# Toeplitz strips stored shifted and loaded once per tile, mixer outputs stored by ScalarE

### What does this kernel compute?

```python
def s5_mixer(x, lam_re, lam_im, log_dt, b_re, b_im, c_re, c_im, d_skip, w_glu, b_glu, h0_f, h0_b):
    u = xf.reshape(bsz, seq_len, N_SSM_GROUPS, SSM_GROUP)
    h_f = ssm_scan(u, lam_f, bb_f, h0_f, False)     # h[t] = lam_bar * h[t-1] + b_bar u[t]
    h_b = ssm_scan(u, lam_b, bb_b, h0_b, True)
    y = (einsum("ghp,blgp->blgh", c_f, h_f) + einsum("ghp,blgp->blgh", c_b, h_b)).real
    y = gelu(y.reshape(bsz, seq_len, D_SSM) + d_skip * xf)
    y = y * sigmoid(y @ w_glu + b_glu)

def trunk_layer(x, mod, h0_f, h0_b, p):
    h = rmsnorm(x, g_pre_mix) * (1.0 + scale_m) + shift_m
    u_a, v_a, u_b = split(h @ w_in)
    y_a = chunk_mlp_mixer(u_a, v_a, ...)            # 128x128 position mixing, 8 heads
    y_b, hf, hb = s5_mixer(u_b, ...)
    mix = concat([rmsnorm(y_a), rmsnorm(y_b)]) @ w_out
    x = x + gate_m * rmsnorm(mix, g_post_mix)
    f = square(relu((rmsnorm(x, g_pre_ffn) * (1 + scale_f) + shift_f) @ w_ff1)) @ w_ff2
    return x + gate_f * rmsnorm(f, g_post_ffn), hf, hb
```

### What does the change do?

Strips are now written eight times, each time shifted by 16 values, so that DRAM holds the finished Toeplitz rows (kt, 8 tiles x 128 rows x 2 KB). A strip store was four transfers per tile, one for each quarter w, with rows of 480 bytes; it is now eight, one for each w and a, each with 16 x 8 pieces of 256 bytes. The load of a tile was eight transfers of 256-byte pieces and is now one with rows of 2 KB. The four ymix stores of a pair are no longer issued by SyncE two to three slots later but by ScalarE, directly after the pair's two gelu evictions, once these are written.

```diff
--- before.py
+++ after.py
@@ -89,7 +89,7 @@
     rec1_d = scratch("rec1", [32, 128, 772])
     rec2_d = scratch("rec2", [32, 128, 864], BF16)
     ub_d = scratch("ub", [2, 128, 2048], BF16)
-    kst_d = scratch("kst", [64, 16, 240], BF16)
+    kt_d = scratch("kt", [8, 8, 16, 8, 128], BF16)
     y_d = scratch("ymix", [2, 8, 128, 1024])
     rows_d = scratch("rows", [2, 2, 2048])
 
@@ -394,8 +394,11 @@
         dv = C("s_dve")
         e.wait_ge(dv.sem, dv["strip", gt])
         for w in range(4):
-            dst = kst_d[8 * gt:8 * gt + 8].rearrange("(a w) h n -> w h a n", w=4)[w]
-            C("st_k%d" % (gt % 2), 16).inc(e.dma_start(out=dst, in_=STRP[gt % 2][32 * w:32 * w + 16, :, :]), gt)
+            for a in range(2):
+                strip = STRP[gt % 2][32 * w:32 * w + 16, a, :]
+                src = bass.AP(tensor=strip.tensor, offset=strip.offset, ap=[list(strip.ap[0]), [16, 8], [1, 128]])
+                dst = kt_d[gt][::-1, :, 4 * a + w, :].rearrange("i h m -> h i m")
+                C("st_k%d" % (gt % 2), 16).inc(e.dma_start(out=dst, in_=src), gt)
 
     def piece(e, i):
 
@@ -906,9 +909,8 @@
         def toeplitz(gt):
             if gt >= 2:
                 e.wait_ge(pe_.sem, pe_["y", 4 * gt - 5])
-            for i in range(8):
-                src = kst_d[8 * gt:8 * gt + 8, :, 16 * (7 - i):16 * (7 - i) + 128].rearrange("g h m -> h g m")
-                C("ld_kt%d" % (gt % 2), 16).inc(e.dma_start(out=KTB[gt % 2][16 * i:16 * i + 16, :, :], in_=src), gt)
+            C("ld_kt%d" % (gt % 2), 16).inc(e.dma_start(out=KTB[gt % 2].rearrange("p g m -> p (g m)"),
+                                                        in_=kt_d[gt].rearrange("i h g m -> (i h) (g m)")), gt)
 
         def shuffle(gt):
 
@@ -925,16 +927,6 @@
             src = ub_d[gt % 2].rearrange("(g h) (j x) -> j h g x", g=8, j=8)
             for j in range(8):
                 C("sh%d" % (gt % 2), 16).inc(e.dma_start(out=U2[gt % 2][16 * j:16 * j + 16, :, :], in_=src[j]), gt)
-
-        def store_y(P):
-            e.wait_ge(ac.sem, ac["y", P, 1])
-            gt, p = divmod(P, 4)
-            for g2 in range(2):
-                for u in range(2):
-                    gl = 2 * p + g2
-                    dst = y_d[u, gt, 16 * gl:16 * gl + 16, :].rearrange("h (j c) -> j h c", j=8)
-                    src = Y2[P % 2][:, g2, u * 128:(u + 1) * 128]
-                    C("st_y2_%d" % (P % 2), 16).inc(e.dma_start(out=dst, in_=src), P)
 
         def head_load(h):
 
@@ -960,8 +952,6 @@
                 rec1(s // 2 + 2)
             if s % 2 == 1 and 7 <= s and (s - 7) // 2 + 3 < 32:
                 rec2((s - 7) // 2 + 3)
-            if s % 2 == 1 and s >= 5:
-                store_y((s - 5) // 2)
             if t == 20:
                 e.wait_ge(pe_.sem, pe_["v", 15])
                 head_load(0)
@@ -977,8 +967,6 @@
                     e.wait_ge(sy.sem, sy[24 + k])
                 for u, q in ((0, 0), (0, 1)) if t == 67 else ((0, 2), (1, 0), (1, 1), (1, 2)):
                     yg_load(e, u, q)
-        for P in (30, 31):
-            store_y(P)
 
     def pool_main(e):
         done, dv, ac, pe_ = C("m_pool"), C("m_dve"), C("m_act"), C("m_pe")
@@ -1193,6 +1181,13 @@
             for g2 in range(2):
                 done.inc(e.activation(out=Y2[P % 2][:, g2, :], in_=PS[6 + g2][:, (P % 2) * 256:(P % 2) * 256 + 256],
                                       func=AF.Gelu_apprx_tanh), ("y", P, g2))
+            e.wait_ge(done.sem, done.n)
+            gt, p = divmod(P, 4)
+            for g2 in range(2):
+                gl = 2 * p + g2
+                for u in range(2):
+                    dst = y_d[u, gt, 16 * gl:16 * gl + 16, :].rearrange("h (j c) -> j h c", j=8)
+                    C("st_y2_%d" % (P % 2), 16).inc(e.dma_start(out=dst, in_=Y2[P % 2][:, g2, u * 128:(u + 1) * 128]), P)
 
         def mod(t):
             e.wait_ge(pe_.sem, pe_["ada", 32 + t])
```

### What did one profiled run look like?

The page is one execution under the profiler, slowest core; times in us unless marked ns, Lnnn a source line. Parts: engine busy times, 40 slices in busy tenths (PEclk is TensorE's granted clock), DMA queues, the critical chain, the costliest instruction groups (busy, mean ns, idle before and its releaser), DMA issues.

```text
span 3149.5 us, 44323 instructions; the slowest of 8 cores (3120.5 to 3149.5 us)
## 1 busy us (share of the span) xinstructions
PE 2724.7 (87%) x14899; PEld 1310.8 (42%) x14899; DVE 1790.8 (57%) x2671; ACT 713.3 (23%) x1249; POOL 657.5 (21%) x569
## 2 busy tenths in 40 slices
PE   2416979989767899999999999997799999999994
PEld 1216534444322444444444444443344444444441
DVE  7765344788858666434544545456634545455458
ACT  2237323333335444321000010000210010000100
POOL 3625312355533222100000000001300000000004
PEclk9998989999878999999999999999999999999997
DMA  9985788888673533555455445444654344344434
GB/s 229 209 207 165 146 157 160 174 177 163 139 195 67 174 134 121 135 79 79 73 77 80 74 75 81 75 74 106 181 127 79 70 80 81 72 76 81 75 73 187
DMA packets 134967, 378.47 MB, mean 120 GB/s; under 512 B 20752, under 2 KB 60496, under 8 KB 122720
## 3 DMA queue, kind: packets, MB, share of 16 engines
q0 software_dynamic: 54640, 207.63, 40.1%
q1 hardware_dynamic: 80112, 168.02, 16.4%
HBM read 508.18 MB, written 75.04 MB: 185 GB/s over the span
## 4 chain that ended last, share of the span: by engine, by line
PE 68%; DVE 11%; DMA 8%; issue 5%; POOL 4%; ACT 2%; SPq 1%; DVEq 0%; POOLq 0%; ACTq 0%
PE PS L1740 27%; PE PS L1765 26%; PE PS L1688 3%; PE PS L1038 2%; DMA SB<-w_ada 2%; PE PS L573 2%; PE PS L1049 2%; PE PS L1057 1%; POOL SB L1656 1%; POOL SB L441 1%; DVE SB L1944 1%; DMA ys<-SB 1%; DVE SB L1930 1%; DMA xpos<-SB 1%; DMA SB<-ub 1%
## 5 line engine op out<-in xcount | busy, mean ns | idle before, releaser
L1765 PE MATMUL PS<-SB 128*128 128x512 bf16 x4096 | 902.4, 382 | 52.6 <-DVE SB L1930 40.6
L1740 PE MATMUL PS<-SB 128*128 128x512 bf16 x4096 | 892.5, 380 | 7.3 <-ACT SB L1859 4.2
L1930 DVE TENSOR_TENSOR SB<-PS,SB 128x512 f32<-128x512 f32 x960 | 656.2, 691 | 143.3 <-DVE SB L1930 117.9
L1765 PEld LDWEIGHTS PS<-SB 128*128 128x128 bf16 x4096 | 402.8, 99 | 547.1 <-issue 73.8
L1918 DVE TENSOR_TENSOR SB<-SB 128x512 bf16<-128x512 f32 x256 | 185.3, 726 | 760.8 <-ACT SB L1859 760.8
L1740 PEld LDWEIGHTS PS<-SB 128*128 128x128 bf16 x4096 | 400.8, 98 | 493.5 <-issue 12.6
L1859 ACT ACTIVATE SB<-PS 128x512 f32<-128x512 f32 x256 | 152.4, 598 | 1458.2 <-PE PS L1740 1458.2
L1576 POOL DMA_DIRECT2D SB<-w_ff x128 | 91.5, 715 | 1616.9 <-PE PS L1740 797.7
L1688 PE MATMUL PS<-SB 128*128 128x512 bf16 x1024 | 226.9, 382 | 7.9 <-DMA SB<-w_out 7.9
L433 PE MATMUL PS<-SB 128*128 128x2 bf16 x1536 | 53.4, 164 | 123.4 <-DMA SB<-w_ada 123.4
L1688 PEld LDWEIGHTS PS<-SB 128*128 128x128 bf16 x1024 | 100.9, 99 | 128.6 <-issue 13.2
(11 more groups left out here) (188 smaller groups left out, 2368.4 us busy)
## 6 DMA issues: line engine op xcount, KB each, us to landing
SB<-w_ff POOLq DMA_DIRECT2D x128, 1024.0 KB, 9.7
SB<-w_ada POOLq DMA_DIRECT2D x96, 512.0 KB, 10.8
SB<-xp SPq DMA_DIRECT2D x16, 1024.0 KB, 5.1
ys<-SB SPq DMA_DIRECT2D x16, 1024.0 KB, 4.1
yp<-SB SPq DMA_DIRECT2D x16, 1024.0 KB, 3.9
SB<-rec SPq DMA_DIRECT2D x32, 386.0 KB, 5.8
rec<-SB SPq DMA_DIRECT2D x16, 516.0 KB, 4.1
SB<-xs SPq DMA_DIRECT2D x8, 1024.0 KB, 38.5
```

Of the source, the lines that this page charges most:

```text
L1740: mm = e.matmul(PS[(G * 8 + i) % 4][:, :], lhsT=wv[:, k, (cc % 2) * 128:(cc % 2 + 1) * 128], rhs=HTU[u][k][:, th * 512:(th + 1) * 512], st ...
L1765: mm = e.matmul(PS[4 + n % 4][:, :], lhsT=AT[G % 2][:, cc, t * 128:(t + 1) * 128], rhs=wv[:, cc, (nb % 2) * 512:(nb % 2 + 1) * 512], start ...
L1930: done.inc(e.tensor_tensor(out=fsl, in0=PS[4 + n % 4][:, :], in1=fsl, op=ALU.add), ("f", G, n))
```

### What were the times without the change?

| | |
|---|---|
| time, median of 3 runs | 3148.12 us (3148.09 to 3150.32) |
| profiled execution | 3151.09 us; span of the slowest core 3149.5 us (cores: 3120.5 to 3149.5 us) |
| busy share of the span | TensorE 87%, VectorE 57%, ScalarE 23%, GpSimd 21% |
| 300 to 400 us | TensorE busy 77.70 us, DMA share 0.73, granted clock 0.93 |
| 500 to 800 us | TensorE busy 92.97, 92.05, 90.33 us per 100 us, DMA share 0.84, 0.83, 0.80 |
| 800 to 900 us | TensorE busy 56.71 us, VectorE 75.08 us, DMA share 0.71 |
| kst stores, kst loads | 32 of 15.0 KB, 64 of 32.0 KB |
| ymix stores | 128 of 64.0 KB |

### Faster or slower?

The kernel needs nearly the same time, 0.48% more.

The changed kernel takes 3163.91 us as the median of its runs, the kernel before 3148.49 us beside it: a ratio of 1.0048, 95% interval 1.0036 to 1.006. It is slower by 15 us. Ratios and their intervals come only from executions at the usual clock; a few executions ran longer, with one die at a lower granted clock (3605.53 us, 0.81), and these count in the medians given beside the ratios, so that a quotient of two medians can differ from the ratio.

A forecast was written before the change was run, and what follows sets the result against it. The prediction took the end to be set by a chain passing through SyncE once, at the mixer's start (strip stores, ub store, ub loads), with TensorE mostly busy later. Terms: +7 - 8 - 3 = -4 us, so 3144 us; range 3130 to 3160.

The forecast's parts named there:

- The end of the mixer: Last ymix stores: eight take SyncE 9.93 us; issuing four right behind the last gelu was to save about 3 us.
- ScalarE's four issues a pair: ymix stores in the mixer: four issues of about 0.65 us per pair, priced at 0 because ScalarE idles.
- The strip stores: Mixer start: last two strips become 16 stores instead of 8, costing +7 us including later landing of the ub store.
- the 2 us added for a later landing: Mixer start: the ub store lands some 2 us later behind 256-byte pieces, an estimate within the +7 us.
- The rival that the forecast named: Mixer start: extra small store packets delay it 15 us or more, middle returns little; about 3157 us; slower given 0.28.
- The middle: Mid-mixer waits for rec and w_ada: fewer small packets and a shorter queue should return about 8 us.

### Why was the prediction wrong?

The forecast was 3144 us, 4 us faster; the change costs 15 us (1.0048, 1.0036 to 1.006). The main cause is the move of the ymix stores to ScalarE: alone it cost 10.4 us (1.0033, 1.002 to 1.0046). The forecast priced ScalarE's part at 0 and put a gain of 3 us on the end of the mixer. The other 4.4 us are the longer strip stores, which were foreseen, and the 8 us expected back in the middle did not come.

**The end of the mixer: 3 us gained was forecast, about 4.5 were lost. This is the step whose sign was wrong.** The forecast looked at the stores that SyncE no longer issues and not at what SyncE does once it is free of them. Before, SyncE waited for each pair's gelu before it issued that pair's stores, and this held back, as a side effect, four 1 MB loads of ymix for the next stage. Freed of it, SyncE issued them 21.0 us ahead of the last scan step instead of 3.2, while the stores of the last pairs were still on their way on ScalarE's queue. In the chain of waits the last store of pair 28 was then in flight for 19.14 us, and on all eight cores the gelu of pair 30, the last but one, waited 10.4 to 12.9 us for the buffer that these stores were reading. The last gelu followed the last scan step by 10.7 to 14.4 us instead of 5.7 to 5.8: 6.8 us more as a mean, less 2.3 won at the barrier ahead of the GLU, the one gain that was foreseen (3 us). With one wait of SyncE moved, so that these loads stay behind the stores of pairs 28 and 29, the gap was 5.8 us again on every core, and the ratio fell from 1.0048 to 1.0031 with the whole change and from 1.0033 to 1.0016 with the stores alone. Each of these two pairs of intervals overlaps; that the early loads open the gap is shown, that they cost 0.17%, 5.4 us, is the size that both pairs agree on.

The Trainium skill, DMA: Bandwidth & Descriptors, section "Issuing engines are not separate DMA queues", says that transfers run on the same 16 DMA engines and interleave, whichever engine started them. The 19.14 us agree: a queue of its own did not shield ScalarE's stores from SyncE's loads.

**ScalarE's four issues a pair, priced at 0 because ScalarE idles most of the mixer: this missed too.** With the four loads held and the strips as before, the kernel that stores from ScalarE still took 1.0016 (1.0001 to 1.003), 5 us. ScalarE does have idle time in every slot, but behind the squares (of the gating mixer's output, in the second half of the slots) that VectorE waits for, and the issues (2.4 to 3 us) were put ahead of them. VectorE waited 4.5 to 5.5 us for ScalarE's squares in the four kernels that store right behind the gelus, and 0.0 in the others. With the issues moved behind the squares the kernel took 1.0004 (0.9994 to 1.0015). The waits are shown; that they make up all of the 5 us is likely and not settled, since the intervals overlap.

**The strip stores, forecast at +7 us: right in kind, a little too large.** With the strip stores and loads changed and nothing else, the kernel took 1.0014 (1.0004 to 1.0025), 4.4 us, with the last two strips issued in 9.61 us instead of 5.44. In the four kernels that have the new strips, the ub store was issued 5.2 us later than in the four that have the old ones (369.0 against 363.8 us, means over all cores), and the first scan input came 5.6 us later (408.7 against 403.1). So the 5 us of longer issue were right, and of the 2 us added for a later landing 0.4 were seen. As foreseen, nothing took this back. The rival that the forecast named, strip stores delaying the start by 15 us or more, is not what happened. That its time of 3157 us lay nearer to the measured one is chance.

**The middle, forecast at -8 us: nothing came.** TensorE's waits within the mixer, means of the eight cores, were 12.5 us for w_ada before and 12.5 after, 5.5 and 6.2 us for w_in_c, 7.4 and 10.0 us for rec; with the strips alone changed they were 12.2, 4.1 and 11.4. The removed issues were long mostly because the queue was full: for the first tile they fell from 22.03 to 0.66 us, and the rec2 loads right behind then took 15.95 instead of 2.18. Fewer and larger packets on SyncE's queue shortened neither the waits for w_ada and w_in_c, which are on GpSimd's queue, nor that for rec, on SyncE's own. On the slowest cores the packets of SyncE's and ScalarE's queues together took 16.2% of the DMA engines' time, and 16.4% before.

So beside +7 for the strips the runs showed about +4.4, beside 0 for ScalarE's issues about +5 (with the barrier's gain of 2.2 us already in it), beside -8 nothing, and, as a cost that the sum did not have, about +5.4 for the early loads. These parts add up to 14.8 of the 15 us; the intervals of the single parts are several microseconds wide.

### What carries over to other kernels?

An issue that waits for a result is also a brake on everything behind it in that engine's order. Before stores are moved to another engine, list what the old engine will issue next once it is free, and ask what that meets; here one later wait gave back a third of the loss. Where an engine idles "most of the time", look at which side of its idle time the new work is put: ahead of what others wait for, 2.4 us a time are not free. And a long issue time in the trace can be a full queue, in which case the next transfer inherits it.

### What was not expected of the hardware?

- An engine that issues transfers can be held by the issue itself. Issuing one ymix store takes ScalarE 0.59 us as a median, but on the slowest core single issues took up to 4.11 us, and the four of pair 28 together 10.64 us (5.4 to 11.1 us over the cores); ScalarE did nothing else in that time. With the four early ymix loads held back it was still 5.9 to 9.4 us, so these loads are not its cause. In both kernels and on all eight cores the issue ended 2.3 to 3.4 us after a 2 MB load of GpSimd, of w_glu, had landed, whose queue took over 80% of the DMA engines for 10 us. That this load holds up the issue is likely from this and was not tested.
- Two transfers that crowd each other can both suffer: the 1 MB loads of ymix took 19.7 us to land against 9.1 before, and 10.9 with the loads held, without any change in the time from the GLU's first matmul to the output projection (98.8, 98.7 and 98.6 us).
